# Second layer: norms of the key/value latent and of the shared rotated key moved between the first query tiles, with places of their own

## The chip, the cores and the metric

One core of one Trainium2 chip. TensorE (PE), VectorE (DVE), ScalarE (ACT) and SyncE (SP, which issues the loads) run programs of their own and meet at semaphores. The metric is the device time of one execution in microseconds, as the median of several; lower is better.

## The reference

Two transformer blocks over 512 tokens of width 1024, the first with 256 context tokens beside them. The first block has two layers; the change lies in its second one, which is latent attention (MLA). What it computes there:

```python
c_q, c_kv, k_pe = split(h @ w_down, [384, 640])          # latents: 384, 256 and 64 wide
kv = (rmsnorm(c_kv, kv_lora_norm) @ w_ukv)               # 8 heads x (128 key + 128 value)
k_nope = rmsnorm(k_nope, k_norm[:128])
k_pe = rmsnorm(k_pe, k_norm[128:])                       # one key part shared by all heads
k_pe = apply_axial_rope(k_pe)                            # rotated, for the 512 tokens only
q = split_norm(rmsnorm(c_q, q_lora_norm) @ w_uq, q_norm) # 8 heads x (128 + 64), the 64 rotated
o = softmax(q k^T / sqrt(192)) v                         # keys: 256 context + 512 tokens
```

rmsnorm(x, g) is x * rsqrt(mean(x^2) + 1e-6) * g. Before it stands the first layer (gated linear attention and a feed-forward part), behind it this layer's feed-forward part and the second block with two layers more.

## The kernel before, in words

Activations are held transposed: features on the 128 partitions, tokens in the free dimension, 512 tokens first and 256 context tokens behind them (NX = 512, NT = 768). A projection is a list of weight tiles of 128 output features. Every product of weights and activations is made with both split into a high and a low part, in three matmuls for each 128 rows: high by high, high by low, low by high (L537, in `linear`). So a tile over 512 tokens with k blocks of rows takes 3k matmuls of 512 columns; one over 768 takes 6k of 384.

Each engine's program is written out by hand in one fixed order; `Counts` keeps how often each semaphore has been raised, so that the same count is waited for on the other engine. SP loads weight tile t into one of three slots as soon as "lin_done" says that tile t - 3 has been multiplied (L472). `ahead` on ACT and on DVE stands once for each tile and makes the high part (ACT, copy) and the low part (DVE, subtraction) of the weights two tiles on. `step` on ACT and DVE makes each instruction wait for the last but one of its engine.

The second layer's projections (ACT from about L1345, DVE from about L1850, PE from L807):

- Six tiles of `mla_w_down`: 0 to 2 are the query latent over the tokens, 3 and 4 the key/value latent over all 768, 5 the shared key, which holds the 64 features twice. ACT copies each from PSUM into the arena.
- Each latent is then normed: ACT squares its tiles (`squares`, three, two and one), DVE adds them into SQSUM (`latent_sum`; for the shared key that is one copy), PE sums over the partitions with a matrix of ones, or with two blocks of ones for the shared key (`latent_sum`, L816), ACT makes the inverse root as logarithm and exponential (`inverse_root`) into T[:, 4], DVE multiplies latent, gain and root into T[:, 3] or T[:, 5], ACT copies that as the high part into the arena, DVE subtracts for the low part ("cn_done"). The shared key has no parts; DVE multiplies it (KPE0), PE multiplies it by the rotation matrix (L841), and DVE finishes the rotation in three instructions (`rotate`: times sine, times cosine, add), which raises "rope_made".
- The query latent is normed beside tiles 3 to 5. The other two are normed behind tile 5, one after the other: ACT runs `latent(1)`, `squares(2)`, `latent(2)`, DVE runs `latent(1)`, `latent_sum(2)`, `latent(2)`, and PE has `latent_sum(1)` and `latent_sum(2)` in a row, all ahead of the first query tile.
- Then comes `pipeline` over 28 tiles (`mla_specs`): 4 query tiles with two heads' rotated parts each (numbers 0 to 3), 8 with the queries' other part, 8 of keys, 8 of values. At step n PE multiplies tile n (`lin`) and sums the squares of tile n - 1 (`stage2`, L779, two matmuls for 512 tokens), and for the rotated ones multiplies tile n - 3 by the rotation matrix (`stage3`, L793). ACT squares and copies tile n out of PSUM and makes the root of tile n - 1. DVE multiplies tile n - 1 by gain and root ("tail_made") and rotates tile n - 3.

Waits that matter around the change, all on PE and in front of the tile's matmuls or behind them:

```python
829:  if n == 3:
830:      pe.wait_ge(*C.next("rope_made"))      # before tile 3: the shared key has been rotated
831:  if n == 12:
832:      pe.wait_ge(*C.next("cn_done", 2))     # before the first key tile
838:  if n == 1:
839:      pe.wait_ge(*C.next("kpe_made"))       # behind tile 1: rotate the shared key
```

PSUM: tiles of the pipeline alternate between banks 0 and 2; `pair(2)`, in banks 4 and 5, takes the sums of the two latents and the sum of even tiles; bank 5 takes the shared key's rotation.

## Time and profile before

| | |
|---|---|
| median of 3 runs | 3118.33 us (3117.57 to 3122.75) |
| the profiled execution | 3121.63 us |
| its span in the profile | 3119.9 us |
| PE busy | 2940.2 us (94%), 15112 matmuls |
| DVE busy | 1591.8 us (51%), 2341 instructions |
| ACT busy | 1180.4 us (38%), 1774 instructions |
| mean granted clock of PE | 0.982 |

Times in the rows are us from the span's start, and durations are us unless marked ns. The latents' norms and the query tiles lie between about 1100 and 1200, the attention begins at 1249.41. A row of a chain or of an engine in order of time gives its start, its length and what it was; in brackets stands how long its engine had been idle before it and on whose signal it went on. "clock" is TensorE's granted clock as a share of 2.4 GHz. L1122 is the line of ACT's `step` and L1526 that of DVE's, so their instructions are told apart by the tiles that they write and read: `temps` is T, `square_sum` is SQSUM, `arena` and `arena_r` are AF and AR, one memory under two types.

### The profile page before, as it was taken

Reading aid. Unit: us, or ns where it says so; the run is one execution under the profiler, and the core shown is the slowest. Engines: PE = TensorE matmul, PEld = TensorE weight load, DVE = VectorE, ACT = ScalarE, POOL = GpSimd, SP = SyncE. Lnnn points to the kernel's source line nnn. Section 1 sums busy time; section 2 is a strip of 40 time slices with the busy share of each in tenths; the row PEclk is TensorE's granted clock in tenths of the full one; section 3 lists DMA queues with packets and bytes.
Section 4 is the critical chain, followed back from the end, with each engine's and each line's share of the span. In section 5 each row is a group of like instructions: output and inputs, shape, how many; then the busy total and the mean of one; then the engine's idle time right before and its main releaser. Section 6 shows DMA issues by size and latency. Waiting matters only on the chain.

```text
span 3119.9 us, 38101 instructions
## 1 busy us (share of the span) xinstructions
PE 2940.2 (94%) x15112; PEld 2439.6 (78%) x15112; DVE 1591.8 (51%) x2341; ACT 1180.4 (38%) x1774; POOL 0.2 (0%) x4
## 2 busy tenths in 40 slices
PE   5999789999999989999999999989999999899999
PEld 4788678999999867677888876558888765578887
DVE  3111665553454344445636548765455467666363
ACT  3111553331233257334424435454233444543232
POOL 0000000000000000000000000000000000000000
PEclk9999899999999999999999999999999999999999
DMA  6665001222122111002323321012323211023223
GB/s 236 230 223 196 14 21 58 62 66 70 55 67 68 48 41 57 1 1 101 101 92 98 104 69 42 28 53 95 104 92 99 83 55 31 28 92 102 94 96 107
DMA packets 69584, 256.01 MB, mean 82 GB/s; under 512 B 7712, under 2 KB 11424, under 8 KB 68768
## 3 DMA queue, kind: packets, MB, share of 16 engines
q1 hardware_dynamic: 69408, 253.59, 24.6%
q8 instruction: 120, 1.97, 0.3%
q14 instruction: 56, 0.46, 0.0%
HBM read 251.46 MB, written 2.10 MB: 81 GB/s over the span
## 4 chain that ended last, share of the span: by engine, by line
PE 82%; DVE 6%; issue 4%; ACT 4%; DMA 3%; SPq 0%; DVEq 0%; ACTq 0%
PE psum L537 68%; ACT temps L1122 2%; DVE arena L1526 2%; DMA modulation_weights<-in_ada 2%; PE psum L859 2%; DVE row_stats L1526 1%; PE psum L576 1%; PE psum L1072 1%; DMA arena<-in_ada_first 1%; PE psum L1046 1%; ACT arena L1122 1%; PE psum L867 1%; PE psum L887 1%; PE psum L939 1%; ACT w_hi L1122 1%
## 5 line engine op out<-in xcount | busy, mean ns | idle before, releaser
L537 PE MATMUL psum<-arena_r,w_hi 128*128 128x512 f32 (+1 forms) x7640 | 2100.7, 374 | 32.9 <-DVE arena_r L1526 23.0
L537 PEld LDWEIGHTS psum<-arena_r,w_hi 128*128 128x128 f32 x7640 | 1390.8, 189 | 265.7 <-issue 92.5
L537 PE MATMUL psum<-arena_r,w_lo 128*128 128x512 f32 (+1 forms) x3820 | 1263.7, 367 | 0.0
L1526 DVE TENSOR_TENSOR w_lo<-w_raw,w_hi 128x1024 fp32r<-128x1024 f32 (+4 forms) x383 | 456.6, 1192 | 742.8 <-ACT w_hi L1122 742.4
L537 PEld LDWEIGHTS psum<-arena_r,w_lo 128*128 128x128 f32 x3820 | 708.7, 189 | 85.6
L1122 ACT ACTIVATE w_hi<-w_raw 128x1024 fp32r<-128x1024 f32 (+4 forms) x383 | 394.5, 1030 | 726.6 <-DMA w_raw<-in_weights 726.0
L1526 DVE SCALAR_TENSOR_TENSOR temps<-psum,vectors,temps 128x511 f32<-128x511 f32 (+1 forms) x264 | 162.1, 656 | 111.4 <-ACT temps L1122 109.8
L1122 ACT ACTIVATE temps<-temps 128x512 f32<-128x512 f32 (+2 forms) x197 | 128.5, 652 | 140.9 <-DVE temps L1526 138.6
L1122 ACT ACTIVATE arena<-psum 128x768 f32<-128x768 f32 (+1 forms) x134 | 96.8, 728 | 198.2 <-PE psum L1059 68.2
L1122 ACT ACTIVATE arena_r<-temps 128x512 fp32r<-128x512 f32 (+1 forms) x105 | 72.3, 689 | 155.7 <-DVE temps L1526 155.7
L1122 ACT ACTIVATE temps<-psum,vectors 128x768 f32<-128x768 f32 (+1 forms) x88 | 77.9, 885 | 128.5 <-PE psum L537 127.0
L1526 DVE TENSOR_TENSOR arena_r<-temps,arena_r 128x512 fp32r<-128x512 f32 (+1 forms) x105 | 80.1, 762 | 71.5 <-ACT arena_r L1122 71.5
L1526 DVE TENSOR_REDUCE row_stats<-psum 128x1 f32<-128x768 f32 (+1 forms) x64 | 69.6, 1088 | 71.0 <-PE psum L867 56.7
L1122 ACT ACTIVATE temps<-X 128x512 f32<-128x512 f32 (+1 forms) x56 | 39.8, 712 | 161.2 <-DVE X L1526 159.9
L1526 DVE SCALAR_TENSOR_TENSOR X<-psum,modulation,X 128x512 f32<-128x512 f32 x72 | 45.4, 658 | 103.7 <-PE psum L537 103.7
L1526 DVE SCALAR_TENSOR_TENSOR temps<-modulation_weights,vectors,temps 128x511 f32<-128x511 f32 x88 | 66.1, 751 | 40.6 <-ACT temps L1122 39.0
L1122 ACT ACTIVATE temps<-psum,fixed_constants 128x512 f32<-128x512 f32 (+1 forms) x61 | 44.9, 736 | 89.2 <-PE psum L939 76.0
L1122 ACT ACTIVATE temps<-psum 128x768 f32<-128x768 f32 (+1 forms) x80 | 52.8, 703 | 47.5 <-PE psum L537 34.1
L1122 ACT ACTIVATE temps<-modulation_weights,vectors 128x512 f32<-128x512 f32 x44 | 36.0, 818 | 85.0 <-DVE modulation_weights L1526 85.0
L1526 DVE SCALAR_TENSOR_TENSOR arena<-temps,vectors 128x512 f32<-128x512 f32 (+1 forms) x46 | 36.5, 793 | 41.2 <-ACT temps L1122 41.2
L859 PE MATMUL psum<-arena 128*128 128x256 f32 (+1 forms) x128 | 50.5, 522 | 6.8 <-ACT temps L1122 3.7
L1122 ACT ACTIVATE temps<-psum,row_stats 128x768 f32<-128x768 f32 x32 | 28.9, 903 | 73.5 <-DVE row_stats L1526 73.5
(160 smaller groups left out, 1965.5 us busy)
## 6 DMA issues: line engine op xcount, KB each, us to landing
w_raw<-in_weights SPq DMA_DIRECT2D x259, 512.0 KB, 3.5
w_raw<-in_weights SPq DMA_DIRECT2D x64, 704.0 KB, 4.0
temps<-in_ada SPq DMA_DIRECT2D x40, 512.0 KB, 3.6
modulation_weights<-in_ada SPq DMA_DIRECT2D x40, 512.0 KB, 4.5
arena<-in_ada_first SPq DMA_DIRECT2D x4, 2048.0 KB, 23.5
w_raw<-in_weights SPq DMA_DIRECT2D x32, 256.0 KB, 2.6
X<-in_xt SPq DMA_DIRECT2D x1, 3072.0 KB, 12.4
phase_constants<-in_const SPq DMA_DIRECT2D x3, 768.0 KB, 7.5
```

Source lines behind the costliest of these rows:

```text
L537: last = mm(lin_at(t, segs, slots, upper)[:, s:s + m], w[:, c], x(k, s, m), start=(k == 0 and a == 0), stop=(k == n_k - 1 and a == 2))
L576: last = mm(PS[32 * j:32 * j + 32, 6 + v % 2, 0:256], CS[:, 2 * k:2 * k + 32], ada_weights(s)[:, j * 256:(j + 1) * 256], start=(k == 0), s ...
L859: mm(flat(2 + n % 2)[:, a:a + m], f_(QN0 + h * NX + q * P, P), f_(MK0 + h * NT + a, m), start=True, stop=False)
L867: last = mm(flat(2 + n % 2)[:, a:a + m], AF[rows, QR0 + h // 2 * NX + q * P:QR0 + h // 2 * NX + (q + 1) * P], AF[rows, KPE0 + a:KPE0 + a + ...
L887: last = mm(PS[:, 2 + h % 2, q * P:(q + 1) * P], VM[:, t, h * P:(h + 1) * P], PT1[n % 4][:, t * P:(t + 1) * P], start=(t == 0), stop=(t == 5))
L939: last = mm(PS[:, 0, :], blk, T[:, n % 2, 0:NX], start=True, stop=True)
L1046: last = mm(PS[:, 4 + 2 * (n % 2) + c, :], AF[64 * c:64 * c + 64, QB0 + j * NX + q * P:QB0 + j * NX + (q + 1) * P], AF[64 * c:64 * c + 64, ...
L1072: last = mm(PS[:, 2, rows], VB[:, t, j * P:(j + 1) * P], PTB[:, t, rows], start=(t == 0), stop=(t == 3))
L1122: act.activation(out_, in_, func, **kw).then_inc(*C.out(signal))
L1526: op(*args, **kw).then_inc(*C.out(signal))
```

## The change

The norms of the key/value latent and of the shared key are cut into parts that stand at the start of steps 0 to 3 of `pipeline`, on ACT and DVE, in a new function `latents(n)`; on PE the sum of the shared key stands behind query tile 0. They no longer use T and SQSUM, which the pipeline uses: the shared key's squares go to KPE_SQ and the two roots to KV_ROOT and KPE_ROOT, which lie in the arena where the inputs of the down projection were; the multiplied latent goes to KV_BUFS, the context columns of six tiles of X, which aren't read after the second layer's first norm, in three runs of 256. DVE's copy into SQSUM falls away, and PE waits for the squares themselves and for the roots by their number. The order that results is:

| step n | ACT ahead of tile n | DVE ahead of tile n | PE behind tile n |
|---|---|---|---|
| before 0 | squares(2) | | latent_sum(1) |
| 0 | root of the latent | two products | sum of the shared key |
| 1 | root of the shared key | its product | |
| 2 | two high copies | two subtractions | rotation of the shared key |
| 3 | | its rotation (3 instructions) | |

The rotation of the shared key on PE moves from behind tile 1 to behind tile 2. On DVE it moves from ahead of step 0 to step 3, behind step 2's product of tile 1. The lines of `lin` ahead of its matmuls, quoted above, stay.

```diff
@@ -442,6 +442,12 @@
         STATE = [T[:, 3, 0:512], SQSUM[:, 0:512]]
         LATENTS = ((3, NX, LC0, 384, CNQ0), (2, NT, LC0 + 3 * NX, 256, CN0), (1, NT, LC0 + 3 * NX + 2 * NT, 64, None))
         E1 = [T[:, 2 + n, :] for n in range(4)]
+        KV_ROOT, KPE_ROOT, KPE_SQ = (f_(a, NT) for a in (6144, 9216, 8448))
+        KV_BUFS = [X[:, 3 * t:3 * t + 3, NX:NT] for t in range(2)]
+
+        def thirds(ap):
+            return ap.rearrange("p (a b) -> p a b", a=3)
+        ROOTS_AHEAD = 4
         PT1 = [AF[:, PT0 + i * NT:PT0 + (i + 1) * NT] for i in range(4)]
         PTB = AF[:, PT2:PT2 + 2048].rearrange("p (t q) -> p t q", q=NX)
 
@@ -809,18 +815,22 @@
             linear(2, ONLY_X, hi, lo, "free_a", 2, progress("h_done", 8))
 
             def latent_sum(m):
-                pe.wait_ge(*C.next("lat_sum"))
+                if m == 2:
+                    pe.wait_ge(*C.next("kpe_squared"))
+                    pe.wait_ge(sems["rs_made"], ROOTS_AHEAD + 1)
+                else:
+                    pe.wait_ge(*C.next("lat_sum"))
                 segs = ONLY_X if m == 0 else ALL
                 dst = PS[:, 4, :] if m == 0 else pair(2)
+                src = KPE_SQ if m == 2 else SQSUM
                 for s, n in pieces(segs):
-                    last = mm(dst[:, s:s + n], blk if m == 2 else ones, SQSUM[:, s:s + n], start=True, stop=True)
+                    last = mm(dst[:, s:s + n], blk if m == 2 else ones, src[:, s:s + n], start=True, stop=True)
                 last.then_inc(*C.out("sum_done"))
             for m in range(2, 6):
                 linear(1, ONLY_X if m < 3 else ALL, hi, lo, "free_a", 2)
                 if m == 3:
                     latent_sum(0)
             latent_sum(1)
-            latent_sum(2)
             specs = mla_specs(QN0, QR0, MK0, MV0)
 
             def lin(n, s):
@@ -835,7 +845,11 @@
                 else:
                     h2, l2 = (lambda k, a, m: r_(CN0 + k * NT + a, m)), (lambda k, a, m: r_(CN0 + 1536 + k * NT + a, m))
                 linear(1, s["segs"], h2, l2, "free_a", 2)
+                if n == 0:
+                    latent_sum(2)
                 if n == 1:
+                    pe.wait_ge(sems["rs_made"], ROOTS_AHEAD + 2)
+                if n == 2:
                     pe.wait_ge(*C.next("kpe_made"))
                     pe.wait_ge(*C.next("pc_dma", 32))
                     mm(PS[:, 5, :], CP[:, PC_ROT:PC_ROT + P], f_(KPE0, NX), start=True, stop=True).then_inc(*C.out("rot_done"))
@@ -1318,9 +1332,10 @@
             residual(ALL, True)
             ffn(1, 0, ALL, mod_shift(0, 1))
 
-            def pipeline(specs, slots):
+            def pipeline(specs, slots, latents):
 
                 for n in range(len(specs) + 1):
+                    latents(n)
                     if n < len(specs):
                         par, sp_ = n % 2, specs[n]
                         t = ahead()
@@ -1348,16 +1363,29 @@
                 n_t, nt, base, _, _ = LATENTS[m]
                 wait(act, C.at("free_a"))
                 for t in range(n_t):
-                    step(T[:, t, 0:nt], f_(base + t * nt, nt), ACT.Square, "lat_sq")
-
-            def latent(m):
-                n_t, nt, _, dim, dst = LATENTS[m]
+                    step(KPE_SQ if m == 2 else T[:, t, 0:nt], f_(base + t * nt, nt), ACT.Square, "kpe_squared" if m == 2 else "lat_sq")
+
+            def latent_root(m):
                 act.wait_ge(*C.next("sum_done"))
-                inverse_root(T[:, 4, 0:nt], PS[:, 4, :] if m == 0 else pair(2), dim, "rs_made")
-                if dst is not None:
-                    for t in range(n_t):
-                        act.wait_ge(*C.next("t_made"))
+                inverse_root((T[:, 4, 0:NX], KV_ROOT, KPE_ROOT)[m], PS[:, 4, :] if m == 0 else pair(2), LATENTS[m][3], "rs_made")
+
+            def latent_high(m):
+                n_t, nt, _, _, dst = LATENTS[m]
+                for t in range(n_t):
+                    act.wait_ge(*C.next("t_made"))
+                    if m:
+                        step(thirds(r_(dst + t * nt, nt)), KV_BUFS[t], ACT.Copy, "h_hi")
+                    else:
                         step(r_(dst + t * nt, nt), T[:, 3 if t % 2 == 0 else 5, 0:nt], ACT.Copy, "h_hi")
+
+            def latents(n):
+
+                if n == 0:
+                    latent_root(1)
+                if n == 1:
+                    latent_root(2)
+                if n == 2:
+                    latent_high(1)
             for m in range(6):
                 t = ahead()
                 act.wait_ge(*C.at("lin_done"))
@@ -1367,13 +1395,12 @@
                 if m == 2:
                     squares(0)
                 if m == 3:
-                    latent(0)
+                    latent_root(0)
+                    latent_high(0)
                 if m == 4:
                     squares(1)
-            latent(1)
             squares(2)
-            latent(2)
-            pipeline(mla_specs(QN0, QR0, MK0, MV0), 2)
+            pipeline(mla_specs(QN0, QR0, MK0, MV0), 2, latents)
             SC = float(192) ** -0.5
 
             def exps(n):
@@ -1826,9 +1853,10 @@
                 step(tt, "dve_own", f_(dst, NX), f_(dst, NX), CP[:, PC_COS:PC_COS + NX], ALU.mult)
                 step(tt, "rope_made", f_(dst, NX), f_(dst, NX), SQSUM[:, 0:NX], ALU.add, after=C.at("dve_own"))
 
-            def pipeline(specs):
+            def pipeline(specs, latents):
                 n_rot = 0
                 for n in range(len(specs) + 3):
+                    latents(n)
                     if n < len(specs):
                         ahead()
                     if 1 <= n <= len(specs):
@@ -1853,8 +1881,6 @@
             def latent_sum(m):
                 nt, n_t = NX if m == 0 else NT, 3 - m
                 dve.wait_ge(*C.next("lat_sq", n_t))
-                if n_t == 1:
-                    step(cp, "lat_sum", SQSUM[:, 0:nt], T[:, 0, 0:nt])
                 for t in range(1, n_t):
                     step(tt, "lat_sum" if t == n_t - 1 else "dve_own", SQSUM[:, 0:nt],
                          T[:, 0, 0:nt] if t == 1 else SQSUM[:, 0:nt], T[:, t, 0:nt], ALU.add, after=None if t == 1 else C.at("dve_own"))
@@ -1862,18 +1888,30 @@
             def latent(m):
                 n_t, nt, base, _, dst = LATENTS[m]
                 dve.wait_ge(*C.next("rs_made"))
-                if m == 2:
-                    step(stt, "kpe_made", f_(KPE0, nt), f_(base, nt), v_("kn_rope"), T[:, 4, 0:nt], ALU.mult, ALU.mult)
-                    dve.wait_ge(*C.next("pc_dma", 16))
-                    rotate(KPE0, PS[:, 5, :])
-                    return
                 for t in range(n_t):
                     buf = T[:, 3 if t % 2 == 0 else 5, 0:nt]
-                    step(stt, "t_made", buf, f_(base + t * nt, nt), v_(("q_lora", "kv_lora")[m], t), T[:, 4, 0:nt],
-                         ALU.mult, ALU.mult)
+                    step(stt, "t_made", buf, f_(base + t * nt, nt), v_("q_lora", t), T[:, 4, 0:nt], ALU.mult, ALU.mult)
                     dve.wait_ge(*C.next("h_hi"))
                     a = dst + t * nt
                     step(tt, "cn_done", r_(a + 1536, nt), buf, r_(a, nt).bitcast(F32), ALU.subtract)
+
+            def latents(n):
+                _, nt, base, _, dst = LATENTS[1]
+                if n == 0:
+                    dve.wait_ge(*C.next("rs_made"))
+                    for t in range(2):
+                        step(stt, "t_made", KV_BUFS[t], thirds(f_(base + t * nt, nt)), v_("kv_lora", t), thirds(KV_ROOT), ALU.mult, ALU.mult)
+                if n == 1:
+                    dve.wait_ge(*C.next("rs_made"))
+                    step(stt, "kpe_made", f_(KPE0, nt), f_(LATENTS[2][2], nt), v_("kn_rope"), KPE_ROOT, ALU.mult, ALU.mult)
+                if n == 2:
+                    for t in range(2):
+                        dve.wait_ge(*C.next("h_hi"))
+                        a = dst + t * nt
+                        step(tt, "cn_done", thirds(r_(a + 1536, nt)), KV_BUFS[t], thirds(r_(a, nt).bitcast(F32)), ALU.subtract)
+                if n == 3:
+                    dve.wait_ge(*C.next("pc_dma", 16))
+                    rotate(KPE0, PS[:, 5, :])
             for m in range(6):
                 ahead()
                 if m == 2:
@@ -1882,10 +1920,7 @@
                     latent(0)
                 if m == 4:
                     latent_sum(1)
-            latent(1)
-            latent_sum(2)
-            latent(2)
-            pipeline(mla_specs(QN0, QR0, MK0, MV0))
+            pipeline(mla_specs(QN0, QR0, MK0, MV0), latents)
             SC = float(192) ** -0.5
 
             def negated_max(n):
```

## Rows read from the trace of the kernel before

**Rows 1.** The profile's page, the chain that ended last, shares by engine

```profile
PE 82%; DVE 6%; issue 4%; ACT 4%; DMA 3%; SPq 0%; DVEq 0%; ACTq 0%
```

**Rows 2.** Chain of waits, 1130 to 1160: start us, us, what

```profile
1135.16 1.30 PE psum L816 x4
...
1136.49 0.91 ACT temps L1122
...
1143.90 0.56 DVE square_sum L1526
...
1147.43 4.98 PE psum L537 x18
1152.41 0.87 PE psum L841 x2
...
1155.90 2.38 PE psum L537 x9
```

**Rows 3.** Chain of waits, 1060 to 1260

```profile
1159.14 2.05 PE psum L537 x9
1161.20 0.86 PE psum L779 x2
...
1174.31 2.09 PE psum L537 x9
1176.42 0.65 ACT temps L1122 x2
```

**Rows 4.** ScalarE in order of time: start us, us, instructions, idle before

```profile
1127.73 1.58 ACT L1122 ACTIVATE temps<-arena 128x768 f32<-128x768 f32 x2
...
1142.15 0.84 ACT L1122 ACTIVATE arena_r<-temps 128x768 fp32r<-128x768 f32 x1 [1.96 <-DVE temps L1526]
...
1152.67 0.52 ACT L1122 ACTIVATE w_hi<-w_raw 128x384 fp32r<-128x384 f32 x1 [1.21 <-DMA w_raw<-in_weights]
1153.10 1.07 ACT L1122 ACTIVATE temps<-psum 128x512 f32<-128x512 f32 x2
1154.17 0.69 ACT L1122 ACTIVATE temps<-psum,fixed_constants 128x512 f32<-128x512 f32 x1
1154.89 0.63 ACT L1122 ACTIVATE temps<-temps 128x512 f32<-128x512 f32 x1
```

**Rows 5.** VectorE in order of time

```profile
1138.30 1.02 DVE L1526 SCALAR_TENSOR_TENSOR temps<-arena,vectors,temps 128x768 f32<-128x768 f32 x1 [7.53 <-ACT temps L1122]
...
1143.02 0.96 DVE L1526 TENSOR_TENSOR arena_r<-temps,arena_r 128x768 fp32r<-128x768 f32 x1 [0.91 <-ACT arena_r L1122]
...
1153.37 0.69 DVE L1526 TENSOR_TENSOR square_sum<-psum,phase_constants 128x512 f32<-128x512 f32 x1 [3.06 <-PE psum L841]
...
1154.69 0.69 DVE L1526 TENSOR_TENSOR arena<-arena,square_sum 128x512 f32<-128x512 f32 x1
...
1160.69 0.75 DVE L1526 SCALAR_TENSOR_TENSOR arena<-temps,vectors 128x512 f32<-128x512 f32 x1 [3.24 <-ACT temps L1122]
```

**Rows 6.** The tile X on VectorE, 1896 to 1960, durations in ns: min/median/max

```profile
L1526 DVE TENSOR_TENSOR temps<-psum,X x5: 683/691/692, 1897.0 to 1948.5; 128x512 f32<-128x512 f32 x5
```

**Rows 7.** Landing time of the weight loads, 1135 to 1170

```profile
DMA to landing us min/median/max: 2.2/2.3/2.4
```

**Rows 8.** PE in order of time, after three of its idle gaps, last bracket idle before

```profile
522.88 1.62 PE L537 MATMUL psum<-arena_r,w_hi 128*128 128x384 f32 x4 [5.53 <-DVE arena_r L1526]
...
1144.51 2.93 PE L816 MATMUL psum<-square_sum,fixed_constants 128*128 128x384 f32 x4 [8.05 <-DVE square_sum L1526]
...
1990.03 2.08 PE L1046 MATMUL psum<-arena 64*128 64x512 f32 x4 [3.50 <-ACT arena L1122]
```

**Rows 9.** Stretches after them: length, PE, PEld, DVE, ACT, POOL, clock, DMA share, GB/s

```profile
522.50:530.00 7.50, 7.12 (x28) 7.15 (x29) 7.50 (x14) 4.43 (x8) 0.00 (x0) 0.64 0.01 2
...
1990.00:1998.00 8.00, 7.97 (x26) 4.44 (x27) 5.97 (x12) 3.77 (x10) 0.00 (x0) 0.65 0.00 0
...
1144.50:1152.00 7.50, 7.50 (x21) 5.37 (x22) 1.02 (x1) 3.25 (x5) 0.00 (x0) 0.69 0.07 19
```

More of the change, by code:

```diff
@@ L395, in build @@
             state_done upd o_done o_taken sq_made on_made ot_done gated u_made silu_made prod_made act_hi act_ready
-            tail_sum tail_rs tail_made rot_done rope_made lat_sq lat_sum cn_done kpe_made
+            tail_sum tail_rs tail_made rot_done rope_made lat_sq lat_sum kpe_squared cn_done kpe_made
             nm_made e_made p_made tp_done pt_made pv_done y_hi y_done od_made
```

## The prediction

> **What bounds the kernel now.** Three views were read, from the whole to the place. The page's chain of waits says that 82% of the span ends in PE's own work and 6% and 4% in VectorE's and ScalarE's [rows 1]: time is to be had only where PE stands still. The chain of waits over the second layer's projections shows such a place [rows 2]. PE ends the sums of the key/value latent (four matmuls, 1.30 us, from 1135.16), and from there the chain is a relay of ScalarE and VectorE, beginning with the logarithm at 1136.49 and ending with the copy into the sum buffer at 1143.90. PE in order of time shows the hole: 8.05 us idle before 1144.51 [rows 8]. The same sum over the shared key then takes 2.93 us in place of 1.30, since the granted clock has fallen to 0.50 (1.2 GHz), and in the 7.5 us behind it the mean is 0.69 [rows 8, 9]. The first two query tiles follow at 1147.43 (18 matmuls, 4.98 us), the key's rotation at 1152.41, and the third tile only at 1155.90 [rows 2], because its low weights are made by VectorE behind the rotated key. From the fourth tile, at 1159.14, PE is the chain itself up to the end of the eighth, which starts at 1174.31 and takes 2.09; then ScalarE begins to set the pace (its square at 1176.42) [rows 3]. The views of ScalarE and VectorE in order of time give the durations below [rows 4, 5].
>
> **The change part by part.** The prices come from the profiled execution: 3121.63 us, of which 3119.9 is the span. The median of the runs is 3118.33, 3.3 below it; I subtract the gain from the median. The measure I use is the start of the fourth query tile, 1159.14 before, because everything behind it is a chain of fixed lengths driven by "tile done" counts.
>
> Removed: the copy of 0.56 us [rows 2], the hole of 8.05, and the late low weights of the third tile. Nothing is computed less apart from that copy. Moved, with ScalarE and VectorE instructions of the same sizes: two roots, two products, two high copies, two subtractions, the rope of the shared key. No DMA is added or removed, and the weight loads are issued by PE's "tile done" counts as before. They land 2.2 to 2.4 us behind their issue [rows 7], so the third tile's (slot free at 1135.2) is there at 1137.6.
>
> The new order, walked on the clock of before, which nothing changes up to 1136.46. PE goes straight into the first query tile, at 2.1 us a tile [rows 3]: 1136.5 to 1138.6. ScalarE copies the last latent (as before), squares the shared key, now in a place of its own (0.79, half of a pair of 1.58 [rows 4]), and makes the latent's root: 0.91 for the logarithm [rows 2] and 0.84, like the copy of that size [rows 4], for the exponential, so 1138.6. Then come the third tile's high weights (0.52), the first tile's square and copy (1.07 the pair [rows 4]), to 1140.2, and the shared key's root: PE's four matmuls (1.30) end at 1139.9, the root at 1142.0. PE does the second tile meanwhile, 1139.9 to 1142.0, and the first tile's sum (0.86 [rows 3]) to 1142.9; the third tile to 1145.0. VectorE has 1.02 for each product and 0.96 for each subtraction [rows 5]: the two products end at 1140.7, the third tile's low weights at 1141.3, the shared key's product at 1143.0. PE can rotate at 1145.0 (0.87 [rows 2]) and sum the second tile to 1146.7. So far PE has hardly stood still.
>
> What is late next: **the fourth tile still waits for the rotated shared key**, a wait that the diff leaves in place, while VectorE's rotation has been put behind its work for the second tile. Behind 1142.0 ScalarE has: weights 0.52, pair 1.07, root of the first tile 0.69 + 0.63 [rows 4] with 0.03 between, the two high copies of the latent (0.84 and 0.75, as the pair of rows 4 overlaps), weights 0.52, pair of the third tile 1.07, root of the second 1.35: 1149.4. VectorE then needs 0.75 for the second tile's product [rows 5] and 2.01 for the rotation (1153.37 to 1154.69 + 0.69 [rows 5]): 1152.2. That takes each whole duration. Instructions that wait for nothing overlap by some 0.1 us (two squares of 0.84 alone take 1.58 [rows 4]); with eight such seams 1151.4. I take that, with 1152.2 and, were every seam 0.15, 1151.0 as ends. Queued behind the waiting PE are the fourth tile, the third's sum and the first tile's rotation, and through them ScalarE and VectorE, which have nothing else to do. The fourth tile starts 1159.14 - 1151.4 = 7.7 us earlier, after a new idle stretch of 1151.4 - 1146.7 = 4.7.
>
> The clock in that stretch: three idle gaps of before, of 3.50, 5.53 and 8.05 us, stand beside 4.7 [rows 8], and behind each the granted clock averages 0.65, 0.64 and 0.69 over 8, 7.5 and 7.5 us [rows 9]. With 0.5 as the lower level, work lost is the shortfall times the stretch: 2.8, 2.7 and 2.3 us. I take 2.5. Below, the bound is nothing (the clock stays at 2.4 GHz), above it 2.8. It isn't hidden, since PE is the chain from the fourth tile to the eighth [rows 3]. Before, the fourth tile started at the full clock. The Trainium skill, "TensorE: Matmul & The Clock Gate", Part 1, holds that the throttled state is the default and activity releases it; by it the change moves a slow stretch rather than removing one, and the trace agrees in all three gaps. With a clock that did not fall the sum would be 7.7.
>
> New places: the products of the latent go to the context columns of X, in three runs of 256, and the roots lie in the arena. The nearest row is VectorE reading X against a two-part view of the same columns: 683 to 692 ns for 512 [rows 6], beside 0.69 for a plain one [rows 5]. So I take nothing. No row shows ScalarE reading such a view; its bound above is its own duration again on both high copies, 1.6 us on the path, and below nothing (it has the same elements to read). VectorE's four have 1 us or more of slack and cost nothing: if the cover went, the two subtractions would delay the second tile's product. The Trainium skill, "Vector Engine (DVE) Microarchitecture Reference", Rate slope and fixed cost, gives 1.0417 ns a column and 75 ns an instruction; by it product and rotation would be an estimated 4 x 0.61 = 2.43 us where rows give 2.76, and the gain 0.3 larger. I stay with the rows, since the rotation's last step waits for its forerunner.
>
> **Sum.** 7.7 - 2.5 = 5.2 us; 3118.33 - 5.2 = 3113.1. Its own bounds: at most 8.1 - 2.3 = 5.8, at least 6.9 - 2.8 - 1.6 = 2.5, and some 1 us either way for the later gaps, whose clock can fall a little earlier or later: 3111.5 to 3116.8.
>
> **Rivals.** *The clock holds* in the new gap: gain 7.7, 3110.6. For it: the gap is shorter than two of the three. Against: the 3.50 one was enough. 0.10. *The fourth tile doesn't wait* (VectorE gets the rotation done by 1146.7): the tile starts 12.4 earlier, 3105.9. Against it is VectorE's order, in which the rotation stands behind a product that needs the second tile's root. 0.06. *The lead is given back* before the attention, because the later tiles are paced by something that doesn't move: 3118.3. For it: from 1176.42 ScalarE sets the pace. Against: that pace too is counted from the tile before, and the weight loads from "tile done". 0.12. *Slower*: the clock, once down, isn't granted again while PE works in short pieces through the fourth to eighth tile, 1159.14 to 1176.4, 17.3 us at full clock. All of it at half costs 17.3, so 7.7 - 17.3 = 9.6 worse, 3127.9; it decides from a slow stretch of over 15.4 us (lost 7.7) on. Against it: the three stretches lost 2.3 to 2.8, so were slow for 4.6 to 5.6. 0.05. The forecast keeps 0.67.
>
> **How the numbers follow.** A measurement of this kernel tells about 0.2%, 6.2 us, from no change. The forecast lies just inside; with its bounds and the measurement's own scatter (3117.57 to 3122.75) some 0.22 of its 0.67 comes out beyond 6.2, 0.45 within. Faster 0.22 + 0.10 + 0.06 = 0.38; within 0.45 + 0.11 = 0.56; slower 0.05 + 0.01 = 0.06. The range reaches from 3109.0 (the rival with the clock, less 1.6 of scatter) to 3117.5, which leaves out the unwaited tile, the slower case and most of the case given back, some 0.2.
>
> **What would show it.** Right: PE runs from the latent's sum into a query tile with no hole near 1136; a hole of 4 to 5.5 us before the fourth tile, released by VectorE; the granted clock at 0.5 in and behind it; the eighth tile's end about 5 us earlier, and the attention too. The clock step is wrong if the mean behind the hole is 1.00; the wait step is wrong if PE has no hole over 2 us there, or its end isn't VectorE's last rotation step; the whole is wrong if the hole at 1136 stays, or the attention starts where it did.

## The result, and the profile after

The changed kernel takes 3109.72 us (median of 8 runs, 3106.38 to 3115.83), the kernel before beside it 3119.19 (8 runs, 3114.87 to 3125.81): a ratio of 0.9965, 95% interval 0.9953 to 0.9977, or 10.9 us (7.2 to 14.6; the two medians differ by 9.5). Run again (e2) it was 0.9973 (0.9962 to 0.9984), 8.4 us. Forecast were 5.2. On the prediction's base of 3118.33 the first ratio gives 3107.4, 1.6 below its range of 3109.0 to 3117.5.

The page's first line, busy time and instructions by engine: the same 15112 matmuls, one VectorE instruction fewer.

```profile
PE 2937.2 (95%) x15112; PEld 2435.8 (78%) x15112; DVE 1590.7 (51%) x2340; ACT 1179.8 (38%) x1774; POOL 0.2 (0%) x4
```

PE in order of time, through the changed head:

```profile
1136.49 1.53 PE L827 MATMUL psum<-arena,fixed_constants 128*128 128x384 f32 x4 [0.18 <-ACT arena L1136]
...
1143.79 1.02 PE L785 MATMUL psum<-temps,fixed_constants 128*128 128x512 f32 x2
1149.32 1.22 PE L543 MATMUL psum<-arena_r,w_hi 128*128 128x512 f32 x2 [4.50 <-DVE arena L1553]
...
1154.84 1.02 PE L543 MATMUL psum<-arena_r,w_hi 128*128 128x512 f32 x2
```

The hole of 8.05 us before 1144.51 [rows 8] is gone, and the late third tile of 1155.90 [rows 2] with it. The sum of the shared key (L827) waits 0.18 us for the latent's root and runs at full speed. The second tile's sum (L785) is the last thing PE does before the fourth query tile, which waits 4.50 us for VectorE. The clock in the hole, behind it and later on:

```profile
1145.00:1149.00 4.00, 0.00 (x0) 0.00 (x0) 2.91 (x6) 1.94 (x4) 0.00 (x0) 0.74 0.01 2
1149.00:1154.00 5.00, 4.68 (x11) 3.51 (x12) 0.73 (x2) 0.44 (x1) 0.00 (x0) 0.53 0.00 0
1154.00:1160.00 6.00, 6.00 (x22) 3.79 (x21) 3.27 (x6) 4.70 (x9) 0.00 (x0) 1.00 0.24 69
```

The columns are those of rows 9; the clock stands behind POOL's: 0.74 in the hole, 0.53 behind it, 1.00 from 1154. In the second profile of the changed kernel (e2) the hole is 4.50 us again, before 1154.35, but there the clock stays 1.00 in it and falls some 0.7 us behind it:

```profile
1149.80:1154.30 4.50, 0.04 (x1) 0.00 (x0) 3.41 (x7) 2.16 (x5) 0.00 (x0) 1.00 0.03 12
1154.90:1158.90 4.00, 4.00 (x10) 2.71 (x9) 0.00 (x0) 0.87 (x2) 0.00 (x0) 0.57 0.00 0
```

ScalarE and VectorE in order of time show the pieces in their new places:

```profile
1138.05 0.91 ACT L1136 ACTIVATE arena<-psum,fixed_constants 128x768 f32<-128x768 f32 x1 [0.33 <-PE psum L827]
...
1142.37 1.56 ACT L1136 ACTIVATE arena_r<-X 128x768 fp32r<-128x768 f32 x2
```

```profile
1136.38 1.95 DVE L1553 SCALAR_TENSOR_TENSOR X<-arena,vectors 128x768 f32<-128x768 f32 x2 [7.82 <-ACT arena L1136]
...
1143.23 1.82 DVE L1553 TENSOR_TENSOR arena_r<-X,arena_r 128x768 fp32r<-128x768 f32 x2
...
1148.57 0.69 DVE L1553 TENSOR_TENSOR arena<-arena,square_sum 128x512 f32<-128x512 f32 x1
```

The two high copies that read X take 1.56 together, the products that write it 1.95, the subtractions 1.82: nothing dearer than the plain ones of rows 4 and 5. The last step of the rotation starts at 1148.57, takes 0.69, and PE starts 0.06 later. Counted from the start of the latent's partition sum (1135.00 before, 1132.79 after), the fourth tile starts at +16.53; forecast were 1151.4 - 1135.0 = 16.4, before it was +24.1. The eighth tile ends at +36.06, before at +41.39: 5.3 us gained here.

The other half of the gain lies where nothing was changed. The table gives, in us, the time between the starts of the same matmuls; they are found in PE in order of time by counting back from the program's end; its columns are named by the time in the first profile of before. What experiments added to a column is in brackets, and has to be taken off.

| profile of | start to 1133 | 1133 to 1176.5 | 1176.5 to 2540 | 2540 to 2760 |
|---|---|---|---|---|
| before | 1133.1 | 43.6 | 1363.4 | 220.3 |
| before, again (e1) | 1129.3 | 43.5 | 1363.1 | 220.1 |
| after | 1130.9 | 38.2 | 1360.7 | 217.4 |
| after, again (e2) | 1135.9 | 37.8 | 1360.8 | 217.3 |
| after, hole filled (e3) | 1133.6 | 36.3 | 1366.4 | 217.5 |
| before, hole filled (e4) | 1132.0 | 41.3 | 1361.8 | 220.3 |
| wait late (e5) | 1129.4 | 33.3 | 1362.5 | 217.6 |
| rope first (e6) | 1131.8 | 34.0 | 1361.5 | 217.5 |
| both moves (e7) | 1135.2 | 31.5 | 1360.8 | 217.6 |
| latent at 0 (e8) | 1132.5 | 41.4 | 1361.0 | 217.5 |
| before + 1 (e9) | 1135.7 | 43.5 | 1366.2 (0.9) | 219.8 |
| before + 2 (e10) | 1129.7 | 43.5 | 1366.9 (1.8) | 220.1 |
| after + 1 (e11) | 1131.3 | 37.8 | 1362.6 (0.9) | 219.0 |
| after + 2 (e12) | 1131.2 | 37.8 | 1362.5 (1.8) | 219.0 |
| before + 3 (e13) | 1131.5 | 43.5 | 1367.9 (2.6) | 219.0 |
| before + 4 (e14) | 1130.3 | 43.4 | 1368.7 (3.4) | 216.9 |
| after + 3 in the head (e15) | 1141.3 | 38.3 | 1367.8 (1.7) | 221.5 |

The first column is the same code in every row and scatters by 12 us; in these profiles it is most of what makes the totals scatter, and no part of the gain. Between the two profiles of before and the two of after, the second column gains 5.3 and 5.7, the third 2.3 to 2.8, the fourth 2.7 to 2.9: 10.4 to 11.3 in all, of which the rest of the span takes back 0.2 to 0.3. Both measured gains, 10.9 (7.2 to 14.6) and 8.4 (5.0 to 11.9), are in keeping with that.

The third and the fourth column hold the same work in both kernels, and behind 1176.5 both have the same sixteen idle gaps of PE over 1.5 us. The windows of these two columns, first for before, then for after:

```profile
1176.65:2540.09 1363.44, 1310.06 (x6088) 1016.86 (x6086) 750.03 (x1104) 574.19 (x872) 0.00 (x0) 0.99 0.22 72
2540.09:2760.34 220.25, 194.68 (x992) 130.14 (x991) 163.09 (x319) 113.35 (x251) 0.00 (x0) 0.97 0.13 40
```

```profile
1169.12:2529.79 1360.67, 1308.23 (x6087) 1015.41 (x6086) 749.65 (x1104) 574.46 (x872) 0.00 (x0) 0.99 0.22 72
2529.79:2747.21 217.42, 191.86 (x992) 127.81 (x991) 163.03 (x319) 113.50 (x251) 0.00 (x0) 0.99 0.13 40
```

In the fourth column the 992 matmuls are busy for 2.82 us less at a clock of 0.99 for 0.97, and PE's idle time is the same: the gain of 2.8 us there is the clock. In the third, 1.83 of the 2.77 us are PE's busy time; the rest is idle time.

### The profile page after: what moved, and what is told of

The parts are those of the page before. It is cut to its first block, busy times and chain, and to the rows that moved or that the text cites. A ratio compares the mean times of both kernels' runs of the same rounds, so it can differ in the third digit from the quotient of the medians.

```text
span 3107.0 us, 38101 instructions
## 1 busy us (share of the span) xinstructions
PE 2937.2 (95%) x15112; PEld 2435.8 (78%) x15112; DVE 1590.7 (51%) x2340; ACT 1179.8 (38%) x1774; POOL 0.2 (0%) x4
## 4 chain that ended last, share of the span: by engine, by line
PE 82%; DVE 5%; issue 4%; ACT 4%; DMA 4%; SPq 0%; DVEq 0%; ACTq 0%
PE psum L543 68%; ACT temps L1136 2%; DMA modulation_weights<-in_ada 2%; DVE arena L1553 2%; PE psum L873 2%; DVE row_stats L1553 1%; PE psum L582 1%; PE psum L1086 1%; DMA arena<-in_ada_first 1%; ACT arena L1136 1%; PE psum L953 1%; PE psum L881 1%; PE psum L901 1%; PE psum L1060 1%; ACT w_hi L1136 1%
```

## The experiments

Added matmuls, where an experiment has any, are of 512 columns in plain float, go to a PSUM bank that nobody uses just then, and have no reader; no kernel leaves work of the reference out. Each ratio is against its twin, the kernel before timed beside it.

**e1, the kernel before again.** No edit.

> The kernel before, unchanged, timed against itself. Theory of scatter (part of the measured 9.5 to 10.9 us came from later gaps in which the granted clock fell for a shorter time in the runs of the changed kernel): the median differs from its twin by up to 3 us either way, and the profile has other stretches at 0.5 than the first one had. Rival (the runs are steadier than that, so that all of the measured gain belongs to the change): within 1 us, with the same stretches.

0.9996 (0.9985 to 1.0007). Its 12 runs lie between 3112.47 and 3127.37, the twin's 26 between 3110.79 and 3128.46. The runs scatter far more than in the first three shown of before, but the stages behind 1133 agreed within 0.4 us in the two profiles. So scatter there is, though not where I had looked for it.

**e2, the changed kernel again.** No edit.

> The changed kernel, unchanged. Theory (the gain worked out locally is 5.2 us, the rest is scatter): between 3 and 8 us below before, and from the end of the latent's partition sum to the end of the eighth query tile 34.8 us, 5.2 less than before's 40.0, give or take 1.2 by how the clock falls. Rival (a systematic gain of 9 to 11 outside that stretch): 9 us or more again, with the stretch still near 34.8.

3112.57 us, 0.9973 (0.9962 to 0.9984), 8.4 us. The eighth tile ends at +35.66, 5.7 less than before's 41.39. The gain is larger than the local one here too, and the table says where: the two later columns repeat the first profile's within 0.1. So these two profiles speak for a systematic gain outside the head, as the rival had it. Whether it comes to the rival's 9 us or more the runs don't decide (5.0 to 11.9).

**e3 and e4, the holes filled.** In the changed kernel, and in the kernel before (each added matmul counts as two in the views):

```diff
                 if n == 3:
+                    for _ in range(5):
+                        mm(PS[:, 7, :], ones, X[:, 0, 0:NX], start=True, stop=True)
                     pe.wait_ge(*C.next("rope_made"))
```

```diff
             latent_sum(1)
+            for _ in range(9):
+                mm(PS[:, 7, :], ones, X[:, 0, 0:NX], start=True, stop=True)
             latent_sum(2)
```

> The changed kernel with five matmuls of 512 columns in plain float, on a PSUM bank that is free and with no reader, in front of the fourth query tile's wait: they fill 4.3 of the 4.5 us in which PE idles. Clock theory: the granted clock stays 1.00 through the stretch, the fourth tile starts as before at +15.4 us from the end of the latent's sum, and the eighth ends 2.3 us earlier than without them; the whole kernel 2.3 us faster than the changed one. Rival (the slow clock is hidden under ScalarE's and VectorE's work): no difference.

> The kernel before with nine such matmuls between the two partition sums, 7.7 us of its hole of 8.05. Clock theory: the shared key's sum takes 1.30 us in place of 2.93, the first two tiles 4.2 in place of 5.0, so the eighth tile ends about 2.4 us earlier; but the third tile waits for VectorE's low weights behind the rotation, which hang on the same sum, so that the full 2.4 arrive. Rival (what was saved sinks into that wait): under 1 us.

PE in order of time for e3, then its clock, then PE for e4:

```profile
1147.36 4.46 PE L841 MATMUL psum<-X,fixed_constants 128*128 128x512 f32 x10
1152.03 0.74 PE L543 MATMUL psum<-arena_r,w_hi 128*128 128x512 f32 x2 [0.21 <-DVE arena L1555]
```

```profile
1144.00:1156.00 12.00, 11.79 (x36) 6.39 (x35) 6.21 (x10) 7.18 (x13) 0.00 (x0) 1.00 0.13 41
```

```profile
1135.20 7.89 PE L824 MATMUL psum<-X,fixed_constants 128*128 128x512 f32 x18
1143.42 1.56 PE L816 MATMUL psum<-square_sum,fixed_constants 128*128 128x384 f32 x4 [0.33 <-DVE square_sum L1528]
...
1152.59 0.73 PE L537 MATMUL psum<-arena_r,w_hi 128*128 128x512 f32 x2 [1.77 <-DVE w_lo L1528]
```

In both the hole is filled, the wait ends when it did, and the clock stays 1.00. In e3 the eighth tile ends at +34.10, 2.0 and 1.6 us ahead of the two profiles of the changed kernel (2.3 expected); in e4 at +39.12, 2.3 ahead of before (2.4 expected), the shared key's sum taking 1.56 in place of 2.93 and the wait for the low weights staying 1.77. So the clock's fall is on the path, at about the price forecast. The whole kernels don't show it. e3 takes 3111.70 us, 0.9977 (0.9967 to 0.9987), beside e2's 3112.57, timed against the same twin: 0.9 less, where 2.3 were expected, and the intervals decide between neither. In its one profile, of an execution of 3115.12 us, the third column is 5.7 us above the changed kernel's, with the same work in it. That was the first sign that the later stages aren't of fixed length. e4: 3117.81, 0.9994 (0.9982 to 1.0005), not to be told from before; but its third column, 1361.8, is 1.3 to 1.6 under before's two, although nothing of its code differs except the filled hole.

**e5, e6 and e7, the new wait shortened.** In e5 PE waits for the rotated shared key behind the fourth tile and the third's sum; in e6 VectorE rotates it a step earlier; e7 has both.

```diff
-                if n == 3:
-                    pe.wait_ge(*C.next("rope_made"))
...
+                    if n == 3 and specs[0].get("latent"):
+                        pe.wait_ge(*C.next("rope_made"))
                     if n >= 3 and specs[n - 3].get("rope") is not None:
                         tail.stage3(specs[n - 3])
```

```diff
                         step(tt, "cn_done", thirds(r_(a + 1536, nt)), KV_BUFS[t], thirds(r_(a, nt).bitcast(F32)), ALU.subtract)
-                if n == 3:
                     dve.wait_ge(*C.next("pc_dma", 16))
                     rotate(KPE0, PS[:, 5, :])
```

> The changed kernel with PE's wait for the rotated shared key moved from ahead of the fourth query tile to ahead of the first tile's rotation. My theory (the 4.5 us in front of the fourth tile are that wait alone, and the clock's fall hangs on them): the fourth tile and the third's sum run in the gap (3.0 us), 1.5 us of idleness are left, the clock falls not at all or for a shorter time; gain over the changed kernel 3.0 us, with the clock 5.3. Rival (another wait ends at the same time as that one, such as the second tile's product): the hole stays over 3 us and the gain under 1.

> The changed kernel with VectorE's rotation of the shared key ahead of the second tile's product, at step 2 in place of step 3. My theory (VectorE's order sets the wait): the rotation ends at about +13 us from the end of the latent's sum in place of +15.4, the hole is 2.2 us in place of 4.5, and with a shorter fall of the clock the gain over the changed kernel is 2 to 4 us. Rival (PE waits for something else by then): under 1 us.

> Both of these. My theory: no hole in front of the fourth tile, the clock 1.00 throughout, the eighth tile ends 4.5 + 2.3 = 6.8 us earlier than in the changed kernel, if ScalarE doesn't set the pace before; the rival expects the same as the better one of the two alone.

PE in order of time, the wait that is left in e5, in e6, and the same place in e7, where the second tile's sum is followed by the fourth tile at once:

```profile
1147.83 1.13 PE L799 MATMUL psum<-arena,phase_constants 128*128 128x512 f32 x2 [1.58 <-DVE arena L1553]
```

```profile
1147.96 0.74 PE L543 MATMUL psum<-arena_r,w_hi 128*128 128x512 f32 x2 [2.22 <-DVE arena L1553]
```

```profile
1148.15 1.02 PE L785 MATMUL psum<-temps,fixed_constants 128*128 128x512 f32 x2
1148.61 1.03 PE L543 MATMUL psum<-arena_r,w_hi 128*128 128x512 f32 x2
```

| | median us | ratio, interval | hole | eighth tile ends | less than after (36.06) |
|---|---|---|---|---|---|
| e5 | 3105.51 | 0.9955 (0.9943 to 0.9967) | 1.58 | +31.12 | 4.9 |
| e6 | 3106.09 | 0.9961 (0.9947 to 0.9975) | 2.22 | +31.82 | 4.2 |
| e7 | 3106.31 | 0.9962 (0.9949 to 0.9975) | none | +29.28 | 6.8 |

The hole's 4.50 us are the one wait, set by VectorE's order: each move takes out what was reckoned, and both together 6.8, the forecast to the tenth. In all three the clock stays 1.00 there. All three are faster than before. Their ratios of 0.9955 to 0.9962 lie below the changed kernel's 0.9965 and 0.9973 too, but most of the intervals overlap, so as whole kernels that isn't shown; nor can they be told from each other, although e7 is 1.8 and 2.5 us ahead in the head.

**e8, the latent's high copies and subtractions at step 0.**

```diff
                 if n == 0:
                     latent_root(1)
+                    latent_high(1)
                 if n == 1:
                     latent_root(2)
-                if n == 2:
-                    latent_high(1)
```

(and VectorE's subtractions at n == 0 in place of n == 2.)

> The changed kernel with the latent's high copies and subtractions at step 0 in place of step 2. My theory (the fourth tile's start is set by the sum of ScalarE's work up to the second tile's root, in whatever order): the fourth tile starts at the same time within 1 us and the kernel is the same. Rival (it is the spreading over the steps that gains): the first tiles are held up by 1.6 us or more each, and 2 to 4 us are lost.

PE, and the copies on ScalarE:

```profile
1143.90 1.13 PE L785 MATMUL psum<-temps,fixed_constants 128*128 128x512 f32 x2 [2.21 <-ACT arena L1136]
...
1154.53 0.73 PE L543 MATMUL psum<-arena_r,w_hi 128*128 128x512 f32 x2 [4.15 <-DVE arena L1552]
```

```profile
1139.02 1.78 ACT L1136 ACTIVATE arena_r<-X 128x768 fp32r<-128x768 f32 x2 [1.08 <-DVE X L1552]
```

My theory fell, and the rival's 2 to 4 us came: the fourth tile starts at +20.15 in place of +16.53, and the eighth ends 3.2 us later (+39.28). ScalarE's work isn't simply a sum. Right behind the root it stands idle 1.08 us for VectorE's products, its root of the shared key comes so late that PE stands 2.21 us in front of the first tile's sum, and the third tile's results are late in turn. So 3.2 us of the local gain of 5.3 hang on the two steps of distance that hide this relay, the clock's falls included (3113.66 us, 0.9980, 0.9971 to 0.9989).

**e9 to e12, one and two matmuls in the feed-forward part near 2170.** In the kernel before (e9, e10) and in the changed one (e11, e12), shown for one; a second line of the edit, which passes the layer's number to `ffn`, only lets `raw == 1` pick this place:

```diff
                         linear(1, segs, hi, lo, "free_v", 4)
+                        if raw == 1 and half == 0 and m == 12:
+                            for _ in range(1):
+                                mm(PS[:, 7, :], ones, CP[:, 0:NX], start=True, stop=True)
```

> The kernel before with one matmul of 512 columns in plain float, without a reader, in the feed-forward part of the second block's first layer, where PE is busy throughout: it moves everything behind it 0.86 us later. In the three profiles of kernels whose later stages lie as before's do, the clock falls for 3.4 us behind the idle gap of 1.9 us near 2546, and the stretch from there to the next 80 us takes 84.9 to 85.3 us; in the seven with changed projections it doesn't, and the same matmuls take 83.3 to 83.4. Theory of place (a short gap costs or doesn't cost the clock by where it falls in time, so that a change far ahead of it moves the cost): this shift of 0.86 is on the side on which it stays, 85 us, total + 0.9. Rival (something in the changed kernels' work removes it): 85 us too.

> The same with two such matmuls, 1.71 us. Theory of place: the stretch falls to 83.4 us, so that the kernel with 1.71 us more work is about as fast as before, or faster by what the next gaps give. Rival: 85 us, and 1.7 us slower than before.

> The changed kernel with one such matmul. Theory of place: the stretch near 2546 rises from 83.4 to 85 us, and the kernel loses 0.86 + 1.6 = 2.5 us against the changed one. Rival: it stays at 83.4 and 0.9 are lost.

> The changed kernel with two. Theory of place: 85 us again, 3.3 us lost against the changed one. Rival: 83.4 and 1.7 lost.

The gap near 2546 is one of the sixteen that both kernels share: PE waits for VectorE's rotation. Here is PE in order of time behind it, and the clock in the 4 us from there, first for before, then after, then e11, and of e12 the clock alone:

```profile
2547.81 1.30 PE L939 MATMUL psum<-temps,fixed_constants 128*128 128x512 f32 x2 [1.87 <-DVE arena L1526]
2548.34 1.62 PE L537 MATMUL psum<-arena_r,w_hi 128*128 128x512 f32 x2
```

```profile
2548.00:2552.00 4.00, 4.00 (x13) 2.87 (x13) 2.60 (x6) 1.61 (x3) 0.00 (x0) 0.57 0.00 0
```

```profile
2537.50 1.10 PE L953 MATMUL psum<-temps,fixed_constants 128*128 128x512 f32 x2 [1.87 <-DVE arena L1553]
2538.03 1.02 PE L543 MATMUL psum<-arena_r,w_hi 128*128 128x512 f32 x2
```

```profile
2537.70:2541.70 4.00, 4.00 (x27) 2.77 (x26) 3.28 (x7) 3.04 (x8) 0.00 (x0) 1.00 0.03 4
```

```profile
2539.45 1.64 PE L956 MATMUL psum<-temps,fixed_constants 128*128 128x512 f32 x2 [1.87 <-DVE arena L1556]
2540.10 1.84 PE L543 MATMUL psum<-arena_r,w_hi 128*128 128x512 f32 x2
```

```profile
2539.60:2543.60 4.00, 4.00 (x12) 2.75 (x13) 2.64 (x6) 1.34 (x3) 0.00 (x0) 0.57 0.00 0
```

```profile
2539.30:2543.30 4.00, 4.00 (x12) 2.72 (x13) 2.64 (x6) 1.33 (x3) 0.00 (x0) 0.57 0.00 0
```

The gap is 1.87 us in before, after and e11 and 1.88 in e12, and the work behind it is the same. In before the clock is 0.57 on average and the two matmuls of L537 take 1.62; in after it is 1.00 and they take 1.02; in e11 and e12 it is 0.57 again, and e11's two take 1.84. The stretch around the gap, which starts a few us ahead of it and is the one whose time the expectations give, takes 84.9, 83.3, 85.1 and 85.1 us. e12 is the clean case: from 1176.5 to the gap it differs from after by the 1.8 us of added work and by nothing else (third column 1362.5 for 1360.7). In e11 the stretch from 1975 to 2110, ahead of the added work, happened to take 0.9 us more than in after (134.5 for 133.6), so that its 0.9 of added work isn't all that moved the gap. So for the changed kernel the theory of place held and its rival fell.

e9 was as expected (85.0). e10 wasn't (85.0 for 83.4). In both, the stretch from 1975 to 2110 had come out 1.9 us longer than in the first profile of before (137.0 for 135.1; e1 has 134.4), though it lies ahead of the added work and its code is before's. With the added work that put the gap elsewhere than I had reckoned. The totals, 3124.00, 3121.84, 3111.31 and 3110.18 us (1.0014, 1.0011, 0.9974 and 0.9970, each by 0.0011 or 0.0012 either way), don't tell one or two microseconds apart, and the loss of 2.5 and 3.3 expected of e11 and e12 wasn't seen in them; in e12's profile the third and fourth columns together are 3.4 above after's.

**e13 to e15, three and four, and three in the head.** e13 and e14 as before with three and four matmuls; e15 in the changed kernel:

```diff
                 if n == 0:
                     latent_sum(2)
+                if n == 10:
+                    for _ in range(3):
+                        mm(PS[:, 1, :], ones, CP[:, 0:NX], start=True, stop=True)
```

> As with one and two matmuls, with three: 2.6 us (0.9 each, as the first two measured, where 0.86 had been expected). With two, the stretch from 1975 to 2110 happened to take 1.9 us longer than in the first profile of before, so that the gap near 2546 lay where it does in before and the test decided nothing. Theory of place: if that stretch is near 135 again, the 80 us behind the gap near 2546 take 83.4 us in place of 85; if it is 137 again, they may take either. Rival (the changed kernel's work removes the cost): 85 in both cases.

> With four: 3.5 us, which is about as long as the shortest stretches at the low clock (3.4 us), so that everything should lie to them as it does in before. Theory of place: 85 us, and 3.5 us slower than before. Rival: 85 us.

> The changed kernel with three such matmuls behind the eleventh query tile, 2.7 us at most, of which ScalarE's pace hides some. Theory of place: the stretches between the attention's start and 2110 change their length though their work is the same: 1249 to 1440 leaves 189.9 for 190.9 or more, as in the profile of the filled kernel, where it was 192.8, and the total moves by something other than the delay, up to 5 us more. Rival (later stages are chains of fixed length): 189.9, and the kernel is slower by the delay of 2 to 2.7 us.

e14, PE behind the same gap, and its clock:

```profile
2550.14 1.10 PE L942 MATMUL psum<-temps,fixed_constants 128*128 128x512 f32 x2 [1.89 <-DVE arena L1529]
2550.67 1.03 PE L537 MATMUL psum<-arena_r,w_hi 128*128 128x512 f32 x2
```

```profile
2550.30:2554.30 4.00, 4.00 (x27) 2.77 (x26) 3.33 (x7) 3.00 (x7) 0.00 (x0) 1.00 0.01 4
```

e13: the stretch from 1975 to 2110 was 136.9 us again, and the stretch around the gap took 84.9, which the expectation left open; the fourth column is 219.0, 1.2 under before. e14: that stretch is 136.9 too, the gap is 1.89 us, the clock stays 1.00, the stretch around it takes 83.4 and the fourth column 216.9, 3.3 under before's, although this is the kernel before with nothing but work added. The rival (that the changed projections remove the cost) falls. So does my expectation for this run: I had thought that four matmuls bring everything back to where it was. e9, e10, e13 and e14 are the clean series: their stretches to 2110 agree within 0.1 us, and with 0.9, 1.8 and 2.6 us of added work the clock falls at the gap, with 3.4 it doesn't.

What "place" means can be read from all 17 profiles, which all have this gap. The time from the span's start doesn't sort them: the gap ends at 2542.80 in e4 and at 2542.66 in e8, and behind it the clock is (first e4, then e8):

```profile
2543.30:2547.30 4.00, 4.00 (x14) 2.84 (x12) 2.30 (x6) 2.31 (x4) 0.00 (x0) 0.59 0.00 0
```

```profile
2543.20:2547.20 4.00, 4.00 (x27) 2.91 (x26) 3.10 (x8) 3.36 (x9) 0.00 (x0) 1.00 0.12 25
```

The distance from the end of the last stretch at 0.5 before it does sort them. It is 441.7 to 442.1 us in six profiles without a fall (after, e2, e3, e6, e8, e15), 442.3 to 444.0 in six with one (e1, e4, e9, e10, e12, e13), and 444.9 in e14 without. In the other four the last low stretch had ended earlier: 482.9 and 483.1 without a fall (e7, e5), 483.9 and 484.3 with one (before, e11). This order was found in the profiles afterwards; no run tested it.

e15: the stage right behind the head takes 1.7 us more for its added work; 1249 to 1440 takes 192.6 us (189.9 in after), 1440 to 1640 201.2 (199.8), 1975 to 2110 134.8 (133.6), and the fourth column is 4.1 above after's. The theory of place held here and its rival fell. The profiled execution was the slowest of the ten, 3130.17 us, but the median agrees in kind: 3117.86 us, 0.9988 (0.9978 to 0.9997), so that 1.7 us of work have taken some 5 to 7 us of a gain of 8.4 to 10.9. The totals of e13 and e14 are 3124.24 and 3123.05 (1.0011 and 1.0008).

## Why the prediction was right and wrong, by its steps

- **The hole of 8.05 us and the late third tile go.** Right.
- **The fourth tile waits for the rotated shared key, from 1146.7 to 1151.4.** Right: a hole of 4.50 for 4.7, ended by VectorE's last rotation step, at +16.53 for +16.4; e5 to e7 show that it is this wait and VectorE's order. Without the clock the eighth tile would end 7.3 us earlier (e3 against before), forecast were 7.7.
- **The clock falls in it and costs 2.5.** Right in kind in the first profile; in the second (e2) it fell only behind the hole. In size 2.0 and 1.6 (e3 against after and e2). The Trainium skill, "TensorE: Matmul & The Clock Gate", Part 1, holds that activity releases the throttle; the traces agree in the filled holes, where the clock stayed at 1.00 (e3 from 1144 to 1156, and e4).
- **New places cost nothing.** Right [rows 4, 5 against the rows of after].
- **VectorE's last product and the rotation.** By the slope and fixed cost of the Trainium skill, "Vector Engine (DVE) Microarchitecture Reference", Rate slope and fixed cost, the estimate was 2.43 us. In after they run from 1146.59 to 1149.26, 2.67 us; the measurement decides, and it speaks for the rows of before, 2.76 less one seam.
- **The head gains 5.2.** Right, 5.3 and 5.7. It comes from 7.3 - 2.0 (or - 1.6) where 7.7 - 2.5 was forecast, so two terms were each a little too large, and their errors cancelled in part.
- **"Everything behind it is a chain of fixed lengths", with "some 1 us either way for the later gaps".** This is the step that failed. The term for the later stages stood in the sum at nothing, give or take 1. They gained 5.1 to 5.6 us more, 2.3 to 2.8 before 2540 and 2.7 to 2.9 behind it. Behind 2540 the gain is the clock, 0.99 for 0.97 over the same matmuls and the same idle time, behind gaps of PE that the change doesn't touch; before 2540 two thirds of it are PE's busy time. e12 and e14 show that at the gap near 2546 it is where the gap lies in time that decides, and not what was changed in the head; e15 and e3 that the stages between 1249 and 2110 move in the same way, by up to 5.7. That the whole of the later gain arises so is argued from these and from the windows; one gap alone was tested. Nor is the term the same in every profile: in e9, e10, e13 and e14, before's own code between 1975 and 2110 took 1.9 us longer than in before.
- **The range.** Its lower end took 1.6 us of scatter off the one rival, and the measured ratio lies another 1.6 below it. With 5 us for the later stages the sum would have been 3108.1. The chance of 0.38 for faster followed from that term too: all other parts of the sum were there.
- **The rivals.** None came: the clock fell, the tile waited, the lead was not given back, and the low clock ended 4.4 us behind the hole's end (4.1 in e2), with no stretch of over fifteen.

What stays open: why in before and after alike the later stages repeat so closely in most profiles, when the time at which they are reached scatters by up to 12 us from the first column; why before's stretch from 1975 to 2110 took 1.9 us more in four of its profiles; and which of the later gaps will cost what after a given shift. They were seen, and not explained.

## What to carry to other kernels

Walk the new order through, engine by engine, with durations from the trace: it gave the new wait, its place and its length to 0.2 us, and the two-line moves that remove it (e5, e6). Then don't take the stages behind the change for fixed: where PE has short idle gaps, a shift of one or two microseconds alone moved the time by 1.6 to 1.8 at one gap (e12) and, with three added matmuls, by some 5 to 7 in all, their own 1.7 included (e15), so a gain or loss of that size in a whole kernel isn't proof of what an edit does; compare the stretch that was edited, between the same instructions, and give the rest of the sum an error of several microseconds. A small filler on PE in a hole left the wait's end where it was here and showed what the clock takes there (e3, e4).

## What the hardware showed that I had not expected

- The same gap of 1.87 to 1.89 us of PE is followed by a mean clock of 0.57 or of 1.00 over the next 4 us. What distinguished the cases was where it lay in time: 1.8 us of work, some 375 us earlier, brought the fall about in the changed kernel (e12), and in the kernel before it was there with 2.6 us of added work (e13) and gone with 3.4 (e14). It is worth 1.6 us.
- At that gap the distance from the last stretch at the low clock sorts 17 profiles into those with a fall and those without; the time from the span's start doesn't.
- Filled holes kept the clock at 1.00 and gained 1.6 to 2.3 us where they were, but in its profile one of these kernels (e3) lost 5.7 us further on.
- Reading and writing a view of three runs of 256 cost neither ScalarE nor VectorE anything: 1.56 us for two copies of 768 columns, 1.95 and 1.82 for two products and two subtractions, where plain ones take 0.84, 1.02 and 0.96 each [rows 4, 5].
